# Second-tile attention of a decoder step, taken out of its own loop and spread over the expert dots

### What is the reference?

```python
# attention, per query: three branches, gated (prompt tiles)
o = gate[..., 0:1] * o_cmp + gate[..., 1:2] * o_sel + gate[..., 2:3] * o_win
# the samples' past: 2048 rows per sample in pages of 128 rows, compressed 32 rows to one
hid = jax.nn.gelu(jnp.einsum('bnlshd,slde->bnshe', blocks, cmp_w1) + cmp_b1[:, None, :])
ckv = jnp.einsum('bnshe,sed->bnshd', hid, cmp_w2)
# the layer
x = x + g1[:, None] * (mixed @ w_out)
h = rmsnorm(x, norm_ffn) * (1.0 + sc2[:, None]) + sh2[:, None]
x = x + g2[:, None] * peer_ffn(h, ...)
# the experts, per token: 8 heads x 16 rows
act = jax.nn.gelu(jnp.einsum('nd,nhkd->nhk', hb, u_tab[eid]))
out = jnp.einsum('nhk,nhkd->nd', gate * act, v_tab[eid])
```

### What was edited?

The attention loop ends after the first tile's 8 heads. The second tile's 8 heads run in the window, between the first tile's dots 8 to 32, three dots to a head; behind each head TensorE turns two pages. Their value rows are copied aside and their distances made later, by GpSimd. w1 is loaded in three parts, the largest after the last head, and GpSimd holds gather 36 and those behind it until w1 has landed. Pages are turned into another place (xhT), the second tile's gate is taken in one piece after the loop, the third query tile is loaded in two halves, and the cleared pad moves from GpSimd to VectorE.

```diff
 # pe_kv, act_kv, dve_kv: the loop, each
-            for i in range(N_ATT):
+            for i in range(HEADS):
...
+                if i == 4:
+                    dve.wait_ge(sem("o_normed"), HEADS)
+                    dve.wait_ge(sem("z_ready"), 1)
+                    dve_o_gate(dve, 0, P)
...
 # pool_att
+            pool.wait_ge(sem("cmpk_ready"), 3)
+            for kt in range(NT):
+                for br in range(2):
+                    mark(sem("rows_kept"), pool.tensor_copy(kept_rows[:, kt, 2 * br:2 * br + 2, :], kvr[:, kt, 6 + 4 * br:8 + 4 * br, :]))
+            pool_distances(pool, sem("rows_kept"), 1)
...
+        def pe_late_att(pe):
+            pe.wait_ge(sem("keyscores"), HEADS)
+            pe.wait_ge(sem("rows_out"), 8)
+            pe.wait_ge(sem("rows_kept"), 4)
+            for h in range(HEADS):
+                kh = h // 4
+                mm = pe.matmul(bank(2)[:, h * NCP:(h + 1) * NCP], pT3[:, h, col(1)], ckTp[:, kh * NCP:(kh + 1) * NCP], start=True, stop=True)
+            mm.then_inc(sem("cmp_late_mm"), 1)
+            pe_att_scores(pe, HEADS)
+            pe_att_scores(pe, HEADS + 1)
+            pe_ids(pe, 0)
+            pe.wait_ge(sem("ids_ready"), 1)
+            for i in range(HEADS, N_ATT):
+                if i + 2 < N_ATT:
+                    pe_att_scores(pe, i + 2)
+                pe_att_turn(pe, i)
+                if i > HEADS:
+                    pe_att_out(pe, i - 1)
+                if i == HEADS:
+                    pe.wait_ge(sem("score_read"), HEADS + 1)
+                for n in range(2):
+                    pe_page_turn(pe, 2 * (i - HEADS) + n)
+            pe_att_out(pe, N_ATT - 1)
...
+        def act_late_att(act):
+            act_att_exps(act, HEADS)
+            act_att_exps(act, HEADS + 1)
+            for i in range(HEADS, N_ATT):
+                act_att_turned(act, i)
+                if i + 2 < N_ATT:
+                    act_att_exps(act, i + 2)
+                for n in range(2):
+                    act_page(act, 2 * (i - HEADS) + n)
...
 # pe_out
-            pe.wait_ge(sem("o_moved"), N_ATT)
-            pe.wait_ge(sem("delta_mixed"), HEADS)
+            pe.wait_ge(sem("o_moved"), HEADS)
+            pe.wait_ge(sem("delta_mixed"), 1)
...
 # dve_weights
+            if t == 0:
+                dve.wait_ge(sem("hid_sum"), 2 * NB)
+                dve.memset(xT3[:, :, 0:P], 0.0).then_inc(sem("pad_clear"), 1)
...
 # dve_window
             dve.sem_inc(sem("work_clear"), 1)
-            dve_dots(dve, 0, 4, SLOTS)
+            dve.wait_ge(sem("cmp_late_mm"), 1)
+            step(dve, c, dve.tensor_copy(cmp_late, bank(2)[:, 0:HEADS * NCP]))
+            dve_att_tops(dve, HEADS)
+            dve_dots(dve, 0, 4, 6)
+            dve_att_tops(dve, HEADS + 1)
+            dve_dots(dve, 0, 6, 8)
+            for i in range(HEADS, N_ATT):
+                n = 8 + 3 * (i - HEADS)
+                dve_att_scale(dve, i)
+                dve_dots(dve, 0, n, n + 1)
+                if i + 2 < N_ATT:
+                    dve_att_tops(dve, i + 2)
+                dve_dots(dve, 0, n + 1, n + 2)
+                if i > HEADS:
+                    dve_att_move(dve, i - 1)
+                dve_dots(dve, 0, n + 2, n + 3)
+            dve_att_move(dve, N_ATT - 1)
+            dve_dots(dve, 0, 32, SLOTS)
...
 # sp_cmp
-            for n in range(4):
+            for n in range(8):
                 load_cmp(sp, n)
...
+            for to, s, l0, l1, stage in w1_parts:
+                if (stage, s) == (1, 0):
+                    for i in range(4, 8):
+                        sp.wait_ge(sem("page_T"), 2 * i - 6)
+                        load_cmp(sp, 2 * i)
+                if stage == 0:
+                    sp.wait_ge(sem("work_clear"), 1)
+                if stage == 1:
+                    sp.wait_ge(sem("o_mm_att"), N_ATT)
                 sp.dma_start(to, io["cmp_w1"][0, s, l0:l1].rearrange("l d e -> d l e")).then_inc(sem("w1_back"), 16)
...
 # pool_gather
-                if e == 40:
-                    pool.wait_ge(sem("rows_out"), 8)
-                    pool.memset(xT3[:, :, 0:P], 0.0).then_inc(sem("pad_clear"), 1)
+                if e == 36:
+                    pool.wait_ge(sem("w1_back"), 16 * (len(w1_parts) + 1))
```

More of the change, by code:

```diff
@@ L106, in layer_program @@
         ring = sb("ring", [P, RING, SLOT])
-        xT = sb("xT", [P, KD * TC])
-        hT = sb("hT", [P, KD * TC])
+        xhT = sb("xhT", [P, 2 * KD * TC])
+        xT, hT = xhT[:, 0:KD * TC], xhT[:, KD * TC:2 * KD * TC]
         pT = sb("pT", [P, NBLK * TC])
@@ L996, in dve_o_norm, with dve_o_gate @@
                 dve.tensor_tensor(mix3[:, 8 + h, :], mix3[:, 8 + h, :], bank(4 + h % 4)[:, 0:TC], ALU.mult).then_inc(sem("o_normed"), 1)
[L998 to L1001, removed]
+        def dve_o_gate(dve, lo, hi):
+            dve.scalar_tensor_tensor(mix3[:, 8:16, lo:hi], mix3[:, 8:16, lo:hi], gnT, pT3[:, B_Z:NBLK, lo:hi], ALU.mult, ALU.mult
+                                     ).then_inc(sem("delta_mixed"), 1)
         def pe_step(pe):
@@ L1105, in layer_program @@
         cvp3 = cvp.rearrange("p (h d) -> p h d", h=KVH)[0:NCP]
-        score = [work[:, 4608:5128], work[:, 5128:5648], levels[:, 0:520]]
+        scores_at = [[work[:, 4608:5128], work[:, 5128:5648], levels[:, 0:520]],
+                     [work[:, 4608:5128], work[:, 5128:5648], work[:, 2048:2568]]]
+        score_of = lambda i: scores_at[i // HEADS][i % 3]
+        kept_rows = pT[:, 2112:3136].rearrange("p (t c d) -> p t c d", t=NT, d=HD)
+        dist_kept = pT[:, 3696:3952]
         PT = [v3(work, 5648 + 640 * i, 5, P) for i in range(2)]
         stat = [[cols(f"{n}{i}", 3) for i in range(3)] for n in ("top", "total")]
-        dist3, cdist3, cseen3 = v3(dist, 0, NT, T), v3(cdist, 0, NT, NCP), v3(cseen, 0, NT, NCP)
+        dist_of = [dist[:, 0:T], dist_kept]
+        cdist3, cseen3 = v3(cdist, 0, NT, NCP), v3(cseen, 0, NT, NCP)
+        value_rows = lambda t, kt, br, kh: kvr[:, kt, (6 if br == 0 else 10) + kh, :] if t == 0 else kept_rows[:, kt, 2 * br + kh, :]
         G_W1 = G_NEXT
-        cmp_scores = lambda i: bank(i % 2)[:, 2 * P:2 * P + NCP] if i < HEADS else bank(2 + i % 2)[:, 0:NCP]
+        cmp_late = pT[:, 5024:5024 + HEADS * NCP]
+        cmp_scores = lambda i: bank(i % 2)[:, 2 * P:2 * P + NCP] if i < HEADS else cmp_late[:, NCP * (i - HEADS):NCP * (i - HEADS + 1)]
         N_ATT = NT * HEADS
@@ L1198, in pe_kv @@
             pe.wait_ge(sem("q_scaled_att"), 1)
[L1200 to L1225, removed]
+            pe_att_scores(pe, 0)
+            pe_att_scores(pe, 1)
             pe_o_spread(pe, range(4, HEADS))
@@ L1228, in pe_kv @@
             pe.wait_ge(sem("o_normed"), HEADS)
-            for i in range(N_ATT):
[L1230 to L1234, removed]
-                if i >= 1:
[L1236 to L1241, removed]
+            for i in range(HEADS):
+                if i + 2 < HEADS:
+                    pe_att_scores(pe, i + 2)
+                pe_att_turn(pe, i)
+                if i >= 1:
+                    pe_att_out(pe, i - 1)
@@ L1242, in pe_kv, with pe_att_scores @@
                 if i + 2 < 8:
                     pe_outer(pe, i + 2)
-            outputs(N_ATT - 1)
+            pe_att_out(pe, HEADS - 1)
+        def pe_att_scores(pe, i):
+            t, h = divmod(i, HEADS)
+            kh, nk = h // 4, P * (t + 1)
+            q = pT3[:, h, col(t)]
+            if i >= 2:
+                pe.wait_ge(sem("score_read"), i - 1)
+            pe.matmul(bank(i % 2)[:, 0:nk], q, pT3[:, B_SK + kh, 0:nk], start=True, stop=True)
+            mm = pe.matmul(bank(i % 2)[:, nk:2 * nk], q, pT3[:, B_WK + kh, 0:nk], start=True, stop=True)
+            if t == 0:
+                mm = pe.matmul(cmp_scores(i), q, ckTp[:, kh * NCP:(kh + 1) * NCP], start=True, stop=True)
+            mm.then_inc(sem("score_mm"), 1)
@@ new lines, in pe_att_turn, with pe_att_out @@
+        def pe_att_turn(pe, i):
+            t, s = i // HEADS, score_of(i)
+            pe.wait_ge(sem("p_ready"), i + 1)
+            if i >= 1:
+                pe.wait_ge(sem("pt_moved"), i)
+            for k in range(2 * (t + 1)):
+                pe.transpose(bank(4 + i % 2)[:, k * P:(k + 1) * P], s[:, k * P:(k + 1) * P], ident[:])
+            pe.transpose(bank(6)[0:NCP, 0:P], s[:, 512:520], ident[:]).then_inc(sem("pt_T"), 1)
+        def pe_att_out(pe, i):
+            t, h = divmod(i, HEADS)
+            kh = h // 4
+            pe.wait_ge(sem("pt_moved"), i + 1)
+            if i >= 1:
+                pe.wait_ge(sem("o_moved"), i)
+            for k in range(2 * (t + 1)):
+                br, kt = divmod(k, t + 1)
+                pe.matmul(bank(7)[:, 0:P], value_rows(t, kt, br, kh), PT[i % 2][:, k, :], start=k == 0, stop=False)
+            pe.matmul(bank(7)[:, 0:P], cvp3[:, kh, :], PT[i % 2][0:NCP, 4, :], start=False, stop=True).then_inc(sem("o_mm_att"), 1)
@@ new lines, in layer_program, with pe_page_turn @@
```

(154 more changed lines are left out.)

45 lines of the change are left out of this document (26 added, 19 removed).

### Where does the old version spend its time?

One profiled execution on the slowest core, in us unless ns is written; L12 is line 12 of the kernel. 1 busy time (PEld: TensorE's weight loads), 2 busy tenths in 40 slices (PEclk: granted clock), 3 DMA queues, 4 the chain that ended last, 5 costly groups with the idle time before them and its releaser, 6 DMA issues.

```text
span 2625.9 us, 31456 instructions
## 1 busy us (share of the span) xinstructions
PE 1837.9 (70%) x11629; PEld 1208.7 (46%) x11629; DVE 1092.6 (42%) x1948; ACT 417.1 (16%) x944; POOL 705.5 (27%) x600
## 2 busy tenths in 40 slices
PE   5899999988889953676739898674343306565574
PEld 2577777868868952565735565221111202211120
DVE  2200002515674497766670007316877870000014
ACT  0100000122272221435310110201100100000021
POOL 1000000000010024434363223345643662232234
PEclk9999999999999975877869999767656556777686
DMA  9999997444037689999999999999999999999998
GB/s 384 346 327 326 347 326 235 128 110 147 11 110 238 204 285 415 413 412 412 413 419 413 419 415 418 411 406 382 394 393 391 404 390 388 341 422 421 421 419 361
DMA packets 285414, 894.06 MB, mean 340 GB/s; under 512 B 26407, under 2 KB 160603, under 8 KB 212115
## 3 DMA queue, kind: packets, MB, share of 16 engines
q0 software_dynamic: 78384, 569.78, 53.5%
q1 hardware_dynamic: 178962, 296.36, 32.1%
q10 hardware_dynamic: 27916, 25.95, 3.0%
HBM read 883.35 MB, written 17.21 MB: 343 GB/s over the span
## 4 chain that ended last, share of the span: by engine, by line
DMA 40%; PE 34%; DVE 11%; POOL 6%; issue 4%; SPq 3%; ACT 1%; DVEq 0%; POOLq 0%; PEldq 0%; ACTq 0%
DMA sb_ring<-in_peer_u_dram,sb_dist 18%; DMA sb_ring<-in_peer_v_dram,sb_modT 18%; PE ps L426 14%; POOL sb_ring L2741 6%; DVE sb_ring L2186 4%; PE ps L2657 4%; PE ps L213 3%; PE ps L1938 2%; SPq L1429 2%; DMA sb_ring<-in_w_ada_dram 2%; SPq L1428 1%; PE ps L2369 1%; PE ps L777 1%; PE ps L787 1%; PE ps L2406 1%
## 5 line engine op out<-in xcount | busy, mean ns | idle before, releaser
L2186 DVE SCALAR_TENSOR_TENSOR sb_ring<-sb_ring,sb_pT 128x2048 f32<-128x2048 f32 x264 | 603.1, 2292 | 233.5 <-DMA sb_ring<-in_peer_u_dram,sb_dist 189.7
L2741 POOL DMA_INDIRECT sb_ring<-in_peer_u_dram,sb_dist x256 | 393.2, 1536 | 540.5 <-DVE sb_ring L2186 369.8
L2657 PE MATMUL ps<-sb_ring,sb_xT 128*32 128x512 f32 x2048 | 337.2, 757 | 183.5 <-DMA sb_ring<-in_peer_v_dram,sb_modT 181.2
L2741 POOL DMA_INDIRECT sb_ring<-in_peer_v_dram,sb_modT x256 | 253.0, 988 | 553.7 <-PE ps L2657 528.2
L426 PE MATMUL ps<-sb_hT,sb_ring 128*128 128x264 f32 x1600 | 360.3, 387 | 0.0
L426 PEld LDWEIGHTS ps<-sb_hT,sb_ring 128*128 128x128 f32 x1600 | 302.7, 190 | 63.6 <-issue 12.6
L2657 PEld LDWEIGHTS ps<-sb_ring,sb_xT 128*32 128x32 f32 x2048 | 51.1, 121 | 406.8 <-DMA sb_ring<-in_peer_v_dram,sb_modT 351.2
L2485 PE MATMUL ps<-sb_ident,sb_ring 128*128 128x128 f32 x512 | 105.7, 365 | 135.7 <-DMA sb_ring<-in_cache_cmp_kv_dram 110.3
L2485 PEld LDWEIGHTS ps<-sb_ident,sb_ring 128*128 128x128 f32 x512 | 79.6, 187 | 159.6 <-DMA sb_ring<-in_cache_cmp_kv_dram 128.7
L1735 PE MATMUL ps<-sb_work,sb_pT 128*64 128x512 f32 (+1 forms) x96 | 68.2, 803 | 109.2 <-ACT sb_work L1613 107.2
L2539 ACT ACTIVATE sb_pT<-ps 128x256 f32<-128x256 f32 x256 | 127.4, 659 | 99.9 <-PE ps L2485 99.7
(11 more groups left out here) (613 smaller groups left out, 2390.2 us busy)
## 6 DMA issues: line engine op xcount, KB each, us to landing
sb_ring<-in_w_ada_dram SPq DMA_DIRECT2D x48, 2048.0 KB, 10.3
sb_ring<-in_w_in_dram SPq DMA_DIRECT2D x26, 2048.0 KB, 14.3
sb_ring<-in_peer_wq_dram SPq DMA_DIRECT2D x18, 1024.0 KB, 14.6
sb_ring<-in_cache_cmp_kv_dram SPq DMA_DIRECT2D x68, 256.0 KB, 12.5
sb_ring<-in_w_out_dram SPq DMA_DIRECT2D x8, 2048.0 KB, 8.8
sb_ring<-in_cache_cmp_kv_dram ACTq DMA_DIRECT2D x60, 256.0 KB, 10.6
sb_ring<-in_w_out_dram SPq DMA_DIRECT2D x14, 1024.0 KB, 9.5
sb_pT<-in_peer_wq_dram SPq DMA_DIRECT2D x14, 1024.0 KB, 17.0
```

What stands on the lines that cost most here:

```text
L2186: dve.scalar_tensor_tensor(R3(rows), R3(rows), 1.0, h2r[t] if t < NT else R3(h2w), ALU.mult, ALU.mult, accum_out=(dots if t < NT else dots ...
L2657: mm = pe.matmul(bank(G % 2)[32 * q:32 * q + 32, :], w, rows[:, 512 * q:512 * q + 512], start=j == 0, stop=j == last)
L2741: pool.indirect_dma_start(rbuf[e % NBUF], None, io["peer_u" if kind == "u" else "peer_v"][0], bass.IndirectOffsetOnAxis(index, 0)).then_in ...
```

### What were the times without the change?

| what | value |
|---|---|
| time, median of 3 executions (lowest to highest) | 2623.59 us (2622.57 to 2630.21) |
| span of the profiled execution | 2625.9 us |
| busy: TensorE, VectorE, ScalarE, GpSimd | 1837.9, 1092.6, 417.1, 705.5 us |
| moved by DMA | 894.06 MB, mean 340 GB/s |
| dots on VectorE (L2186) | 264, 603.1 us |
| gathers of u rows and v rows on GpSimd (L2741) | 256 and 256 |
| pages turned on TensorE (L2485) | 512 turns of 128x128 |

### Did it help?

New time over old: 1.0037, so close to no change.

The changed kernel took 2636.8 us (median of 10), the kernel before 2629.58 us (median of 10, beside it). The ratio is 1.0037, with a 95% interval of 1.0022 to 1.0051: by this ratio some 10 us slower, where 13 us less had been forecast. The profiled execution spans 2635.5 us.

The account below looks back on a forecast made before the run. VectorE was taken to bound the attention loop, and transfers at 412 GB/s everything read from 980 us on. The terms, 28 - 10 - 4 - 1, gave a gain of about 13 us: 2611 us, range 2598 to 2627 us.

Parts of the forecast that it names:

- The limits: VectorE carries the attention between first tile and output projection, busy 18.35 of 20 us; transfers limit from 980 us, at 412 GB/s.
- The window starts 28 us earlier: Projection, queries and gathers start about 28 us earlier; the projection's first two weight blocks lie ready, so no new wait.
- The heads between the dots: Eight heads between dots add 27 us on VectorE, which becomes the limit; DMA engines idle about 8 to 11 us.
- Holding the gathers until w1 has landed: In the dots' stretch, half-used transfers cost some 4 us more; no bytes are added or removed.
- The cleared pad on VectorE: Clearing the pad on VectorE costs about 1 us.
- The sum: 28 - 10 - 4 - 1, a gain of about 13 us, to 2611 us.
- The strongest way to a slower kernel: Late heads and dots, tied to pages in one order, wait on each other; gathers idle 35 us, not 14; 2632 us.
- The rival theory: Set up for the experiments: the eight heads between the dots cost 20 us or more, w1 and its hold at most 4.
- the hold by itself is to blame: Set up for the experiments: if holding gather 36 alone caused the slower time, removing it would give 2627 us or less.

### Why was the prediction wrong?

The main cause of the slower kernel is the late load of w1. Moving the same 49 of its 64 slabs (3.2 MB) behind dot 31, with the gathers held until they land, cost 16.5 us in the kernel before, with all attention left in its own loop (2641.8 us, ratio 1.0063). In the changed kernel without its late heads it was 21 us: a ratio of 1.0013 with w1 late, and 0.9932 with w1 loaded ahead of the dots and no hold. The earlier start of the window gives only 18 us, so w1 alone about uses it up, and the heads between the dots make the rest of the loss.

Step by step:

- The limits: the attention loop sets the time between the first tile's heads and the projection, and the transfers do in the window. Right for the projection and for most of the window. With the heads left out and w1 early, the whole earlier start arrives at the end (2609.63 us, 17.9 us under the kernel before).
- The window starts 28 us earlier, and the projection needs no new wait for weights. Mis-sized: 18 us. The projection itself started 35 us earlier, 30 us of it the change's, but two weight blocks last only until 798.6 us. The third waited for its load behind the store of the samples' states, until 805.44 us, and the first two pairs of blocks ran in part at half the clock (16.6 and 16.8 us instead of 14.3): together 11 us. The forecast asked only whether the first two blocks were ready and not how long they last. With three quarters of that store left out the wait was gone and the kernel took 2632.26 us, 6 us less by its ratio, but the two intervals overlap.
- The heads between the dots cost about 10 us. Right in mechanism: VectorE was busy 78.49 of 80 us and the transfers ran at 364 GB/s instead of 412, which is 9.3 us. Leaving the heads out gave back 6.3 us, give or take 5 us (1.0013 against 1.0037).
- Holding the gathers until w1 has landed costs some 4 us, and no bytes are added or removed. This is the step that failed. The number of bytes is the same, but not the time at which they move: the kernel before loads most of w1 while VectorE ranks the keys and the DMA engines have little else (353 and 327 GB/s from 950 to 970 us). The changed kernel has 0 GB/s there from 940 to 950 us, because w1's new places are occupied until the last head is done. The term of 4 us should have been 16 to 21, as the two pairs of kernels above measured it. Read from the windows it is 7.8 us of bytes, 5.8 us at 292 GB/s under the hold, and some 5 us at the first v rows. This split isn't shown by runs: with the 49 slabs not loaded at all and the hold left in, the kernel took 2631.23 us, only 4.7 us less by its ratio and not clear of noise.
- The last of these wasn't foreseen at all. With w1 late, the pages end later, the first v rows arrive one by one, TensorE stays at half its clock until about 1404 us, the next gather waits 14.21 us for it, and the transfers fall to 198 and 172 GB/s for 10 us. This is read from the traces; no run changed it alone.
- The cleared pad on VectorE costs about 1 us. Too small to be seen: with the pad moved, the heads left out and w1 early, the whole earlier start arrived.
- The sum: the start of the window was put 10 us too high and the late w1 12 to 17 us too low. Together these cover the some 23 us between the forecast gain of 13 us and the measured loss of 10 us.
- The strongest way to a slower kernel was named as engines waiting on each other in the window, with gathers idle for 35 us and a time of 2632 us. That this lies near the measured time is luck: no such wait held up the dots in the stretch of the heads (VectorE 98% busy), and of the 28.4 us of losses read from the windows 7.8 us are w1's bytes.

The rival theory, that the heads are the main cost, fell: without them the kernel was still not faster than before (ratio 1.0013). That the hold by itself is to blame fell harder: without it, and w1 still late, the kernel took 2662.45 us, 27 us more.

### What carries over to other kernels?

When a change moves buffers, ask for each load not only how many bytes it has but what the DMA engines did at the time at which it used to run. Here the load ran in a stretch in which the transfers had little else to do, and moved into a stretch bound by bytes it cost more than twice its bytes (16 to 21 us for 7.8 us of them). Work taken off the critical path needs room somewhere, and the room can cost as much as the work: here 18 us were gained and 16 to 21 us paid for the place where w1 had lain.

### What did the runs show of the hardware?

- A load gets little beside gathers. In the same 16 us SyncE's queue moved 0.95 MB, in packets of 2 KB, beside running gathers with packets of 7.3 KB on average, and 4.13 MB with the gathers held. The issue of one 512 KB part took 18.67 us instead of 4.88 us.
- The DMA share isn't the throughput. From 960 to 1040 us the engines count as 0.98 busy at 364 GB/s; without the heads the share is 1.02 at 417 GB/s. While SyncE's queue runs almost alone, with the gathers held, the share is 1.09 at 322 GB/s (from 1060 to 1070 us, in the kernel before with w1 moved).
- TensorE's clock followed how the work arrived. Four tokens' matmuls in one piece of 5.24 us were followed by a step of 3.69 us, at a granted clock of 1.00 from 1370 to 1374 us (2.4 GHz); the same four tokens with gaps of 0.55 to 1.96 us were followed by the same step in 7.19 us, at a granted clock of 0.50 from 1385 to 1400 us (1.2 GHz). The Trainium skill, page "TensorE: Matmul & The Clock Gate", section "Part 1: The HAM clock gate", says that the clock is set by how busy the array has been recently; these rows agree with that.
